# Loading the input-projection weights of the next block ahead, and moving the gMLP matmuls into the query and key/value chains

## The diff under test

At the end of the last feed-forward pass of a block the four weight loads of the next block's input projection (u, v, q and kv) are issued, ahead of that block's output stores and of the load of the next input rows. In the new block the chains of the first pair of tiles run their steps 0 to 4 first (the q and kv projections, their sums of squares and the scaling); then the u, v and gMLP matmuls are emitted, with the load of the up-projection wuq between them; then the chains go on from step 5. The matmuls themselves are the same. The bodies of the three new functions are the old code, indented.

```diff
-    def run_chains(chains):
+    def run_chains(chains, lo=0, hi=None):
         n = max(len(c) for c in chains)
-        for si in range(n):
+        hi = n if hi is None else min(hi, n)
+        for si in range(lo, hi):
             for c in chains:
                 if si < len(c):
                     c[si]()
...
+    PRE = {}
...
-        wu = ring_load([ld_full(s_win_u, 4096)])
-        for c in range(4):
...
-        wv = ring_load([ld_full(s_win_v, 4096)])
-        for tt in range(NT):
...
-        for g in range(4):
...
-        wq = ring_load([ld_full(s_win_q, 3072)])
-        wkv = ring_load([ld_full(s_win_kv, 2304), lambda base: (RING(0, 128, base + 2304, (1, 2048)), s_wukv.d(0, (2048, 128), (1, 2048)))])
-        wuq = ring_load([ld_full(s_wuq, 2304)])
+        def pre_or_load(name, pieces):
+            v_ = PRE.pop(name, None)
+            return v_ if v_ is not None else ring_load(pieces)
+        wu = pre_or_load("wu", [ld_full(s_win_u, 4096)])
+        wv = pre_or_load("wv", [ld_full(s_win_v, 4096)])
+        wq = pre_or_load("wq", [ld_full(s_win_q, 3072)])
+        wkv = pre_or_load("wkv", [ld_full(s_win_kv, 2304), lambda base: (RING(0, 128, base + 2304, (1, 2048)), s_wukv.d(0, (2048, 128), (1, 2048)))])
+
+        def emit_IN_u():
+            for c in range(4):
...
+        def emit_IN_v():
+            for tt in range(NT):
...
+        def emit_G():
+            for g in range(4):
...
-            run_chains(chains)
+            if tp == 0:
+                run_chains(chains, 0, 5)
+                emit_IN_u()
+                wuq = ring_load([ld_full(s_wuq, 2304)])
+                emit_IN_v()
+                emit_G()
+                run_chains(chains, 5, None)
+            else:
+                run_chains(chains)
...
                 norm_T(0, 0, 128, 4, TB, skip_stats=True, early=True)
                 early_state["done"] = True
+            if pi == len(passes) - 1 and do_early:
+                PRE["wu"] = ring_load([ld_full(s_win_u, 4096)])
+                PRE["wv"] = ring_load([ld_full(s_win_v, 4096)])
+                PRE["wq"] = ring_load([ld_full(s_win_q, 3072)])
+                PRE["wkv"] = ring_load([ld_full(s_win_kv, 2304), lambda base: (RING(0, 128, base + 2304, (1, 2048)), s_wukv.d(0, (2048, 128), (1, 2048)))])
             for tt in range(ta, tb_):
```

More of the change, by code:

```diff
@@ new lines, in process_block, with mm @@
+        wkv = pre_or_load("wkv", [ld_full(s_win_kv, 2304), lambda base: (RING(0, 128, base + 2304, (1, 2048)), s_wukv.d(0, (2048, 128), (1, 2048)))])
+        def emit_IN_u():
+            for c in range(4):
+                k = rot()
+                def mm(e, c=c, k=k):
+                    ins = None
+                    for kc in range(8):
+                        ins = e.matmul(PS[k](0, 128, 0, (1, NQ)).ap, lhsT=RING(0, 128, wu + c * 1024 + kc * 128, (1, 128)).ap,
+                                       rhs=HT(0, 128, kc * TB, (1, NQ)).ap, start=(kc == 0), stop=(kc == 7))
+                    return ins
+                add("pe", mm, r=[RING(0, 128, wu, (1, 4096)), HT(0, 128, 0, (1, 8 * TB))], w=[PS[k](0, 128, 0, (1, NQ))])
+                o = RK(0, 128, O_UT + c * TB, (1, NQ))
+                add("act", lambda e, o=o, k=k: e.activation(out=o.ap, in_=PS[k](0, 128, 0, (1, NQ)).ap, func=AF.Gelu_apprx_tanh),
+                    r=[PS[k](0, 128, 0, (1, NQ))], w=[o])
@@ new lines, in emit_IN_v, with mm @@
+        def emit_IN_v():
+            for tt in range(NT):
+                k = rot()
+                def mm(e, tt=tt, k=k):
+                    ins = None
+                    for kc in range(8):
+                        ins = e.matmul(PS[k](0, rows, 0, (1, 512)).ap, lhsT=HT(0, 128, kc * TB + tt * rows, (1, rows)).ap,
+                                       rhs=RING(0, 128, wv + kc * 512, (1, 512)).ap, start=(kc == 0), stop=(kc == 7))
+                    return ins
+                add("pe", mm, r=[RING(0, 128, wv, (1, 4096)), HT(0, 128, 0, (1, 8 * TB))], w=[PS[k](0, rows, 0, (1, 512))])
+                o = RK(0, rows, O_V + tt * 512, (1, 512))
+                if is_s:
+                    vf = RI(0, rows, T_SQ, (1, 512))
+                    add("act", lambda e, vf=vf, k=k: e.activation(out=vf.ap, in_=PS[k](0, rows, 0, (1, 512)).ap, func=AF.Gelu_apprx_tanh),
+                        r=[PS[k](0, rows, 0, (1, 512))], w=[vf])
+                    dma(o_v_s.d(0, (512, rows), (1, 512)), vf)
+                    add("pool", lambda e, o=o, vf=vf: e.tensor_copy(out=o.ap, in_=vf.ap), r=[vf], w=[o])
+                else:
+                    add("act", lambda e, o=o, k=k: e.activation(out=o.ap, in_=PS[k](0, rows, 0, (1, 512)).ap, func=AF.Gelu_apprx_tanh),
+                        r=[PS[k](0, rows, 0, (1, 512))], w=[o])
@@ new lines, in emit_G, with mm @@
+        def emit_G():
+            for g in range(4):
+                k = rot()
+                def mm(e, g=g, k=k):
+                    ins = None
+                    for tt in range(NT):
+                        e.matmul(PS[k](0, 128, tt * rows, (1, rows)).ap, lhsT=RK(0, rows, O_V + tt * 512 + g * 128, (1, 128)).ap,
+                                 rhs=CB(0, rows, B_WS + g * 128, (1, rows)).ap, start=True, stop=False)
+                        ins = e.matmul(PS[k](0, 128, tt * rows, (1, rows)).ap, lhsT=CB(0, 1, B_ONE, (1, 128)).ap,
+                                       rhs=CB(0, 1, B_BS + g * 128, (1, rows)).ap, start=False, stop=True)
+                    return ins
+                add("pe", mm, r=[RK(0, rows, O_V, (1, 2048)), CB(0, 128, B_WS, (1, 1152))], w=[PS[k](0, 128, 0, (1, NQ))])
+                o = RK(0, 128, O_YA + g * TB, (1, NQ))
+                u_ = RK(0, 128, O_UT + g * TB, (1, NQ))
+                add("dve", lambda e, o=o, u_=u_, k=k: e.tensor_tensor(out=o.ap, in0=PS[k](0, 128, 0, (1, NQ)).ap, in1=u_.ap, op=ALU.mult),
+                    r=[PS[k](0, 128, 0, (1, NQ)), u_], w=[o])
```

## The program it belongs to

```python
h = rmsnorm(x, w['norm1_g']) * (1.0 + sc1) + sh1
z = h @ w['w_in']                                   # 1024 -> 512 + 512 + 384 + 256 + 32
u, v, c_q, c_kv, k_r = jnp.split(z, IN_SPLITS, axis=-1)
u = jax.nn.gelu(u); v = jax.nn.gelu(v)
y_a = gmlp_mix(u, v, w['w_s'], w['b_s'])            # u * (masked 128x128 mixing of v + bias), 4 groups
q = mla_queries(c_q, pos, ...)                      # rmsnorm, @ w_uq, per-head rmsnorm, rotary
ckv = rmsnorm(c_kv, w['kv_norm_g'])
krope = rope(rmsnorm(k_r, w['kr_g']), pos)
k, vv = mla_keys_values(ckv, krope, w['w_ukv'], w['kn_g'])
y_b = prompt_attention(q, k, vv)                    # 8 heads, causal in chunks of 64
x = x + g1 * (jnp.concatenate([y_a, y_b], axis=-1) @ w['w_out'])
h2 = rmsnorm(x, w['norm2_g']) * (1.0 + sc2) + sh2
gate, up = jnp.split(h2 @ w['w_ffn_in'], 2, axis=-1)
x = x + g2 * ((jax.nn.silu(gate) * up) @ w['w_ffn_out'])
```

## Baseline

| | us |
|---|---|
| time, median of 2 runs | 3865.02 (3770.74 to 3959.31) |
| time of the profiled execution | 3769.31 |
| span of the profiled execution, slowest core (core 1) | 3767.7 |
| busy: PE (TensorE matmul) | 2726.2 (72%) |
| busy: ACT (ScalarE) | 1368.8 (36%) |
| busy: DVE (VectorE) | 874.5 (23%) |
| busy: POOL (GpSimd) | 208.0 (6%) |
| mean granted TensorE clock of core 1 | 0.784 |

### Profiler output for the unedited kernel

How to read it: one execution, slowest core, us unless ns; L and a number is a source line. 1 busy time by engine, 2 the same in 40 slices (tenths; PEclk the granted TensorE clock), 3 DMA queues, 4 the chain that set the end, 5 groups by cost and what they waited for, 6 DMA issues and landing times.

```text
span 3767.7 us, 42053 instructions; the slowest of 8 cores (3737.4 to 3767.7 us)
## 1 busy us (share of the span) xinstructions
PE 2726.2 (72%) x11495; PEld 1102.7 (29%) x11495; DVE 874.5 (23%) x1318; ACT 1368.8 (36%) x2663; POOL 208.0 (6%) x767
## 2 busy tenths in 40 slices
PE   5500056589678967986898588967897788868898
PEld 1100033324233432333233322432243322432233
DVE  0033031241152124112311322212211321112211
ACT  0101343323152225223622373327531673227720
POOL 0000010100020011001000100011000100010000
PEclk9755566759876977697879786989788796978969
DMA  5579826225412521252125211541055102531025
GB/s 183 194 214 309 246 90 210 80 82 170 157 51 85 181 104 59 101 169 96 50 89 176 91 45 48 182 138 49 15 174 175 52 1 73 170 124 57 1 92 168
DMA packets 185304, 447.43 MB, mean 119 GB/s; under 512 B 36469, under 2 KB 69301, under 8 KB 177398
## 3 DMA queue, kind: packets, MB, share of 16 engines
q1 hardware_dynamic: 185082, 444.76, 35.9%
HBM read 390.88 MB, written 53.81 MB: 118 GB/s over the span
## 4 chain that ended last, share of the span: by engine, by line
PE 61%; DMA 15%; DVE 10%; ACT 5%; issue 5%; POOL 2%; SPq 1%; ACTq 0%; DVEq 0%; POOLq 0%
PE ps L1288 9%; PE ps L1291 8%; PE ps L1307 7%; PE ps L1207 6%; PE ps L1255 6%; PE ps L1178 6%; DVE RI L1220 5%; DMA RING<-s_ffn_out 4%; PE ps L1251 3%; PE ps L380 2%; DMA RING<-s_win_u 2%; PE ps L835 2%; PE ps L1223 2%; PE ps L936 2%; DMA KT<-w_ffn_in 2%
## 5 line engine op out<-in xcount | busy, mean ns | idle before, releaser
L1188 ACT ACTIVATE RI<-ps 128x512 bf16<-128x512 f32 (+3 forms) x1176 | 576.0, 571 | 183.6 <-PE ps L1178 177.3
L1207 PE MATMUL ps<-RI,VS 128*65 128x512 bf16 (+4 forms) x1288 | 478.2, 389 | 51.0 <-ACT RI L1188 42.7
L1178 PE MATMUL ps<-RK,KT 96*128 96x512 bf16 (+4 forms) x1288 | 476.7, 393 | 0.0
L1307 PE MATMUL ps<-RING,RK 128*128 128x512 bf16 (+1 forms) x1452 | 380.8, 396 | 96.3 <-DMA RING<-s_ffn_out 85.2
L1288 PE MATMUL ps<-HT,RING 128*128 128x512 bf16 (+1 forms) x1584 | 356.6, 371 | 45.8 <-ACT HT L587 28.6
L1291 PE MATMUL ps<-HT,RING 128*128 128x512 bf16 (+1 forms) x1584 | 350.0, 366 | 0.0
L1220 DVE RECIPROCAL RI<-RI 1x512 f32<-1x512 f32 (+1 forms) x72 | 218.3, 3033 | 522.4 <-ACT RI L1217 505.5
L1297 ACT ACTIVATE RI<-ps 128x512 f32<-128x512 f32 (+1 forms) x198 | 109.7, 556 | 501.6 <-PE ps L1291 501.1
L1299 DVE TENSOR_TENSOR RK<-ps,RI 128x512 bf16<-128x512 f32 (+1 forms) x198 | 126.6, 640 | 667.5 <-ACT RI L1297 661.5
L1207 PEld LDWEIGHTS ps<-RI,VS 128*65 128x65 bf16 (+1 forms) x1288 | 147.3, 124 | 413.8 <-issue 401.5
L1255 PE MATMUL ps<-RING,RK 64*128 64x512 bf16 (+1 forms) x528 | 237.2, 628 | 0.0
(11 more groups left out here) (200 smaller groups left out, 2525.3 us busy)
## 6 DMA issues: line engine op xcount, KB each, us to landing
RING<-s_ffn_in SPq DMA_DIRECT2D x198, 512.0 KB, 4.7
RING<-s_ffn_out SPq DMA_DIRECT2D x374, 256.0 KB, 3.6
XB<-x_p SPq DMA_DIRECT2D x16, 2048.0 KB, 7.8
KT<-w_ada SPq DMA_DIRECT2D x16, 1536.0 KB, 8.3
KT<-w_ffn_in SPq DMA_DIRECT2D x8, 2816.0 KB, 22.3
RI<-x_p SPq DMA_DIRECT2D x32, 512.0 KB, 3.8
y_p<-XB SPq DMA_DIRECT2D x32, 512.0 KB, 2.9
KT<-w_ffn_out SPq DMA_DIRECT2D x11, 1024.0 KB, 8.1
```

The source lines that it names most:

```text
L1178: ins = e.matmul(PS[k](0, rk_, s_ * NQ + c0_, (1, NQ - c0_)).ap, lhsT=KT(0, 96, h * SEQ + kt * 128, (1, rk_)).ap, rhs=QTv(0, 96, h * TB + ...
L1188: add("act", lambda e, pt=pt, k=k, rk=rk, c0=c0, ncol=ncol: e.activation(out=pt.ap, in_=PS[k](0, rk, c0, (1, ncol)).ap, func=AF.Exp, scale ...
L1207: ins = e.matmul(PS[acc](0, 65, c0_, (1, NQ - c0_)).ap, lhsT=VS(0, rk_, kt * 520 + h * 65, (1, 65)).ap, rhs=RIb(0, rk_, pb + s_ * NQ + c0_ ...
L1307: ins = e.matmul(PS[kk](0, rows, 0, (1, 512)).ap, lhsT=RK(0, 128, j * TB + tt * rows, (1, rows)).ap, rhs=RING(0, 128, wf + 2048 + half * 5 ...
```

## Expected

At block boundaries TensorE was taken as bounded by DMA, and the same bytes still had to pass. Hidden work less a table load netted 1 us per boundary, 8 in all: 3769.31 less 8, about 3760 us, range 3700 to 3825.

## On the chip

Run time went down by 0.58%.

| | before | after |
|---|---|---|
| time, median | 3770.78 us (11 runs, 3760.28 to 3959.31) | 3754.3 us (12 runs, 3741.65 to 3930.89) |
| ratio to before, 95% interval | 1 | 0.9942 [0.9926, 0.9958] |
| profiled execution: slowest core | core 1, 3767.7 us | core 5, 3753.5 us |
| the same core 1 | 3767.7 us | 3731.4 us |
| mean granted TensorE clock of core 1 | 0.784 | 0.786 |

On both sides single executions were disturbed and ran some per cent longer; the ratio leaves them out, so it, not the medians, is the measure. 0.58% of 3770.78 are 22 us. One core alone is a rough measure: core 1 lost 36.3 us between the two profiles, while core 5 went from 3737.4 to 3753.5 us. The total at the boundaries is therefore also given as a mean of all eight cores.

What follows compares the result with a forecast made beforehand.

Steps and rivals of the forecast that it cites:

- TensorE waits 16.6 us a boundary for the u weights: Block boundary: 132.5 us over eight boundaries waiting for u weights; without it q and kv projections start about 10 us earlier.
- The second tile's statistics must wait for the input rows: Block boundary: their scratch in XB waits for rows queued behind 4.0 MB weights, 1.05 MB stores; most u matmuls wait until near 1013.
- The rows are there 26 us after the last feed-forward matmul: Boundary shown: 7.1 MB from about 980 at 244 GB/s take 27 to 29 us, so XB is there near 1008.
- The faster rival: Boundary transfers run at a higher rate side by side, XB 8 us sooner, 3690 us; faster by over 2% had chance 0.20.
- The sum: First query-chain transpose: work before it ends near 1032 against 1034.08; with the table load, net 1 us gained per boundary, 8 in all.
- the rows' term: Boundary shown: the input rows' arrival in XB, put near 1008, which holds back the second tile's statistics and most u matmuls.
- From the scaling to the transpose 19 us: Boundary shown: after the scaling, near 1013, the rest of u (6 us), v and gMLP (13 us) end near 1032.
- One more activation table load of 1.28 us in each block comes back: Each block: one added activation table load costs 1.28 us, charged against the gain at the boundary.
- The strongest way to the slower side: Each boundary grows 10 us if stores wait behind all weights and rows come 10 us later: 3850 us; slower had chance 0.12.
- The sign: Whole kernel: the change was forecast to make it faster, 3760 us against 3769.31.
- the class of the result: Whole kernel: time within 2% of before, given chance 0.68.

## Review

### Why the change brought so little, and how the prediction stood

The main cause: the change took the weights out of the boundary's wait, and the input rows of the next block took their place. Their load is issued behind 4.0 MB of weights and the output stores, the rows are in use 20.6 us after the last feed-forward matmul (at 992.42, the matmul's end at 971.83), and the buffer that it fills is scratch of the second tile's query and key/value chains, which the change moved ahead of the u, v and gMLP matmuls. With that row load left out the changed kernel took 0.9756 of the time before, not 0.9942, and the wait of the u matmuls for the scaling fell from 77.3 to 20.3 us. With the early loads kept and the matmuls back in their old place it took 0.9724: then u, v and gMLP cover the rows' journey. The moved matmuls alone, without the early loads, took 1.0046. So the early loads are the whole gain, and beside them the moved order costs some 2.2% of the time, because it makes TensorE wait for the rows. Without the row load the same order is not clearly slower than the early loads alone (0.9756 and 0.9724, with intervals that overlap). Whether a scratch of its own for the second tile, with the row load kept, would do as much was not run.

Point by point:

- TensorE waits 16.6 us a boundary for the u weights, and the change takes this out: held. The first projection comes 7.6 us after the last feed-forward matmul, not 16.8; 9.2 us, where about 10 were forecast.
- The second tile's statistics must wait for the input rows, which queue behind weights and stores, and with them most u matmuls: held, and it decided the result. In the boundary shown ScalarE waited 8.03 us for the rows, and TensorE 9.11 us for the scaling behind them.
- The rows are there 26 us after the last feed-forward matmul (1008, less 982): mis-sized. They were in use after 20.6 us, in the mean of core 1's eight boundaries after 20.8. The weights' issue began 3.9 us before the last matmul's end, where 2 were put, and 7.1 MB took 24.5 us, 291 GB/s, where 244 had been read from the 12.9 us between the issue of the row load and the first u matmul before. That reading counted the rows and the u weights alone: by the profile 286 GB/s passed in those 12.9 us, since loads issued behind them ran beside them. Within them nothing moved in the first 2.2 us, and 386 GB/s in the last 6.7. The faster rival (rows 8 us sooner, 3690 us) had the direction right; it was 5.2 us.
- The sum: the forecast had the first transpose 2.1 us earlier, before the table load was charged. The rows came 5.2 us earlier than put, the stretch from the rows to the transpose was 1.7 us longer (25.7, not 24), and the boundary from which the forecast counted, 52.0 us, is 1.6 us longer than core 1's mean of 50.4: 2.1 + 5.2 - 1.7 - 1.6 = 4.0, beside 3.9 measured. So the rows' term is the one that made the forecast gain, 1 us a boundary and 0.25% in all, too small against 3.9 us on core 1, 2.4 in the mean of the cores and 0.58% of the time; two smaller errors took back 3.3 us of it. That the gain still came out so near (22 us, where 9 were forecast) is in part luck: the rows' term alone was off by some 42 us over core 1's eight boundaries.
- From the scaling to the transpose 19 us: it took 20.7 us (996.75 to 1017.49); about right.
- One more activation table load of 1.28 us in each block comes back: the loads are there (the row below, of the changed kernel on core 1, has no counterpart before: 9 loads, 1283 ns each), but the stretch from the first transpose to attention grew only from 44.4 to 44.6 us. That it was covered by work done earlier was not tested.

```profile
L1036 ACT ACT_TABLE_LOAD x9 | 11.5, 1283 | 0.7 <-DVE RI L1028 0.6
```

- The strongest way to the slower side, 3850 us, if the stores wait behind all the weights and the rows come 10 us later: the stores did wait (10.3 us to landing in the boundary shown, 3.0 before), but the rows came 5.2 us earlier than put, not 10 later.

The sign, the mechanism and the class of the result were as forecast; only the small gain was put at less than half its size.

### What to carry to other kernels

When loads are moved ahead in a queue, ask what stands behind them and who needs it first: here a store and the row load that waits for it became the wait that TensorE ended on. A prefetch and a reordering that comes with it are two changes; time them apart, since one can eat the other. A buffer that is both a load's target and somebody's scratch ties the scratch's user to that load; here nothing even reads what it loads, since the normalised input was made earlier and the rows are loaded again behind the chains.

### What the runs showed of the hardware

In the boundary shown a 512 KB store that was queued behind 4.0 MB of weight loads took 10.3 us from issue to landing, 3.0 us in the kernel before, where these loads were issued behind it; the next load, which waits for both stores, was issued 11.5 us after the first of them, not 4.3. The Trainium skill, page "DMA: Bandwidth & Descriptors", section "Queues, rings and completion order", says that on each DMA engine descriptors are consumed in ring order. These stores agree: issued last, they landed at 983.6 and 984.7, behind the q weights that TensorE started on at 979.70.

In the same boundary core 1's DMA engines moved 415 GB/s from 973 to 983 us, while weights and stores were queued, 113 GB/s from 983 to 987, where the last store landed and the row load was issued, and 406 GB/s from 987 to 991. So the 291 GB/s above is a mean over a stretch with a hole in it: a load that has to wait for a store to land left these engines nearly idle for about 4 us.
